# The odd layer split by stream: the context's half placed beside the first layer's gathers, with the last 16 of the 24 adaLN pieces of the second layer behind it

**Profiler page.** The page is one execution under the profiler, slowest core; times in us unless marked ns, Lnnn a source line. Parts: engine busy times, 40 slices in busy tenths (PEclk is TensorE's granted clock), DMA queues, the critical chain, the costliest instruction groups (busy, mean ns, idle before and its releaser), DMA issues.

```text
span 3371.9 us, 28914 instructions
## 1 busy us (share of the span) xinstructions
PE 2709.5 (80%) x9388; PEld 1468.9 (44%) x9388; DVE 1954.4 (58%) x4583; ACT 703.0 (21%) x1643; POOL 1763.6 (52%) x1667
## 2 busy tenths in 40 slices
PE   8888887898899999777777997676665767777777
PEld 5556453454555333222223645575565622222222
DVE  1335548777564655666652365678753466666653
ACT  2221222333121211222222222111110122222221
POOL 1003658777676776777774000233210277777775
PEclk9999999999999999999999898887777899999999
DMA  7345989999999999999998120000003499999998
GB/s 299 125 144 208 369 324 351 355 355 346 411 394 386 411 412 411 409 409 409 408 408 311 69 75 13 1 1 1 1 1 112 134 370 407 408 407 378 405 406 336
DMA packets 243667, 942.62 MB, mean 280 GB/s; under 512 B 28416, under 2 KB 28864, under 8 KB 228544
## 3 DMA queue, kind: packets, MB, share of 16 engines
q0 software_dynamic: 223472, 809.16, 61.9%
q1 hardware_dynamic: 20048, 131.62, 10.3%
HBM read 939.52 MB, written 1.15 MB: 279 GB/s over the span
## 4 chain that ended last, share of the span: by engine, by line
PE 45%; DMA 18%; POOL 15%; DVE 11%; issue 8%; ACT 3%; SPq 0%; DVEq 0%; ACTq 0%; POOLq 0%
POOL big L1197 15%; PE bank L1377 15%; DMA big<-in_peer_v_dram,big 15%; PE bank L970 5%; PE bank L1511 4%; PE bank L388 3%; PE bank L515 3%; DMA big<-in_peer_u_dram,big 2%; PE bank L1126 2%; PE bank L902 2%; DVE big L1935 1%; PE bank L776 1%; DMA big<-mods_scratch 1%; DVE big L1995 1%; PE bank L1793 1%
## 5 line engine op out<-in xcount | busy, mean ns | idle before, releaser
L1377 PE MATMUL bank<-big 128*128 128x512 f32 x3072 | 1479.9, 615 | 377.5 <-DMA big<-in_peer_v_dram,big 259.9
L1309 DVE SCALAR_TENSOR_TENSOR big<-big 128x1024 f32<-128x1024 f32 x768 | 937.5, 1222 | 605.6 <-DMA big<-in_peer_u_dram,big 603.5
L1377 PEld LDWEIGHTS bank<-big 128*128 128x128 f32 x3072 | 541.4, 191 | 1223.7 <-DMA big<-in_peer_v_dram,big 646.1
L1197 POOL DMA_INDIRECT big<-in_peer_u_dram,big x768 | 811.7, 1057 | 384.9 <-issue 231.1
L1197 POOL DMA_INDIRECT big<-in_peer_v_dram,big x768 | 822.9, 1071 | 335.5 <-PE bank L1377 182.7
L1343 ACT ACTIVATE big<-fix,big 128x128 f32<-128x128 f32 x768 | 268.4, 394 | 594.8 <-PE bank L1377 502.1
L1951 POOL TENSOR_TENSOR big<-big 128x512 f32<-128x512 f32 x40 | 54.4, 1364 | 517.6 <-ACT big L1825 454.4
L388 PE MATMUL bank<-big,cs 128*2 128x256 f32 x768 | 179.4, 388 | 18.2 <-DMA big<-in_wstream_dram 13.2
L970 PE MATMUL bank<-big 128*128 128x256 f32 x768 | 173.6, 385 | 1.7 <-ACT big L1086 1.0
L970 PEld LDWEIGHTS bank<-big 128*128 128x128 f32 x768 | 148.2, 194 | 29.9 <-issue 10.1
L1511 PE MATMUL bank<-big 128*128 128x512 f32 (+1 forms) x384 | 145.6, 534 | 6.2 <-ACT big L1558 6.2
(11 more groups left out here) (316 smaller groups left out, 2837.6 us busy)
## 6 DMA issues: line engine op xcount, KB each, us to landing
big<-in_wstream_dram SPq DMA_DIRECT2D x116, 1024.0 KB, 7.9
big<-in_peer_u_dram,big POOLq DMA_INDIRECT x768, 6.9
big<-in_peer_v_dram,big POOLq DMA_INDIRECT x768, 6.9
big<-mods_scratch POOLq DMA_DIRECT2D x7, 512.0 KB, 6.0
big<-mods_scratch SPq DMA_DIRECT2D x5, 512.0 KB, 16.0
big<-in_c_dn_dram SPq DMA_DIRECT2D x1, 1216.0 KB, 5.2
R<-in_ctx_in_dram SPq DMA_DIRECT2D x1, 1024.0 KB, 9.6
R<-in_x_dram SPq DMA_DIRECT2D x1, 1024.0 KB, 7.7
```

What stands on the lines that cost most here:

```text
L1197: nc.gpsimd.indirect_dma_start(ring[:, m % RING, :], None, tab(l, which), bass.IndirectOffsetOnAxis(idx[:, g % 4, k:k + 1], 0)).then_inc(l ...
L1309: nc.vector.scalar_tensor_tensor(out=uring[:, m % RING, :], in0=uring[:, m % RING, :], scalar=1.0, in1=hts[t // 2 if l == 0 else 0][:, t % ...
L1377: last = nc.tensor.matmul(yb[half][:, :], diag[:, m % DIAG, :], vring[:, m % RING, half * 512:(half + 1) * 512], start=(h == 0 and k_ == 0 ...
```

**Timings so far.**

| | before |
|---|---|
| median of 3 runs | 3362.5 us |
| lowest, highest | 3362.17, 3363.98 us |
| the profiled execution | 3373.7 us, span 3371.9 us |
| TensorE, VectorE busy | 2709.5 us (80%), 1954.4 us (58%) |
| ScalarE, GpSimd busy | 703.0 us (21%), 1763.6 us (52%) |
| mean granted TensorE clock | 0.936 |
| moved by DMA | 942.62 MB, mean 280 GB/s |

**Reference program.**

```python
def reference(x, ctx, ...):                      # 256 tokens of x, 256 of ctx, D = 1024, float32, two layers
    for l in range(2):
        mx, mc = adaLN(l, c), adaLN(l, c_ctx)    # silu(c) @ ada_w[l] + ada_b[l], six vectors each
        hx = _rms(x) * (1 + mx[1]) + mx[0]
        hc = _rms(ctx) * (1 + mc[1]) + mc[0]
        if l % 2 == 0: ox, oc = _even_mixer(hx, hc, ...)     # attention, two kinds of heads
        else:          ox, oc = _odd_mixer(hx, hc, ...)      # gated delta rule
        x = x + mx[2] * ox
        x = x + mx[5] * _peer(_rms(x) * (1 + mx[4]) + mx[3], ...)
        if l == 0:
            ctx = ctx + mc[2] * oc
            ctx = ctx + mc[5] * _peer(_rms(ctx) * (1 + mc[4]) + mc[3], ...)
    return x

def _odd_mixer(hx, hc, ...):     # 8 heads of 128, chunks of 64 tokens
    qx, kx, vx, zx, gx, bx = _dn_project(hx, ...)   # matmul, 5-tap conv over tokens, silu, l2 norm, gates
    qc, kc, vc, zc, gc, bc = _dn_project(hc, ...)
    for d, rev in enumerate((False, True)):
        o_c, s_c = _dn_direction(qc, kc, vc, gc[d], bc[d], 0, rev)     # of the context only s_c is used
        o_x, _   = _dn_direction(qx, kx, vx, gx[d], bx[d], s_c, rev)   # per chunk: triangular solve, then a scan
    return _dn_out(o_x of both directions, zx, ...)

def _peer(h, ...):               # per token and head: top 16 of 16384 rows
    act = gelu(u_tab[e] . h);  return sum(gate * act * v_tab[e])
```

**Change tried.** The odd mixer becomes a function of the stream. The context's part (norm, 16 projection blocks for 256 tokens, four inverses, four scans of 4 chunks, which leave a state in SBUF) becomes side work of the PEER of layer 0, from slot 274 on, when the context's residual is done; VectorE does there what GpSimd does for x. Behind the last slot stays the part of x: 24 blocks for 256 tokens, and two lanes, each with an inverse and a scan of 4 chunks that starts from the stored state. Of the adaLN pieces of layer 1, 8 stay ahead of the context's half and 16 come behind it. The 8 weight pieces of k and v are loaded twice. Both streams' halves yield at each step, and side work that is left after the last slot is run there.

```diff
 def weave(main, side, rate):
 
+
     due = 0.0
     for slot, _ in enumerate(main):
         while side is not None and due <= slot:
             w = next(side, None)
             if w is None:
                 side = None
+            elif w < 0:
+                due = max(due, -w)
             else:
                 due += w / rate
-    assert side is None
+    if side is not None:
+        for _ in side:
+            pass
...
         F = Feed(front_slots, f_ld, ada(0, 0, 8) + [W_EVIN + i for i in (6, 7, 0, 1, 2, 3, 4, 5)] + ada(0, 8, 20) + run(W_EVOUT, 4) + run(W_WQ[0], 8))
-        GF = Feed(side_slots, g_ld, ada(0, 20, 24) + [W_EVIN + i for i in (6, 7, 0, 1, 2, 3, 4, 5)] + run(W_EVOUT, 4) + run(W_WQ[0], 8) + ada(1, 0, 24))
+        GF = Feed(side_slots, g_ld, ada(0, 20, 24) + [W_EVIN + i for i in (6, 7, 0, 1, 2, 3, 4, 5)] + run(W_EVOUT, 4) + run(W_WQ[0], 8) + ada(1, 0, 8) + run(W_DNIN + 4, 8) + ada(1, 8, 24))
         H = Feed(dn_slots, h_ld, run(W_DNIN, 16) + run(W_DNOUT, 4) + run(W_WQ[1], 8))
...
-                r_ready.give(ins) if t == NT - 1 else dv(ins)
+                r_ready.give(ins) if t in (CTX_TILES - 1, NT - 1) else dv(ins)
...
+            for k_ in range(TOPK):
+                yield
...
+        def blocks_of(s):
+            return list(range(8, 24)) if s == 0 else list(range(24))
+
+        def root_at(s):
+            return 16 if s == 0 else 24
+
...
+        def pe_odd_project(s, feed):
+            o = O[s]
+            blocks = blocks_of(s)
+            nc.tensor.wait_ge(pa.free, pa.opened)
             nc.tensor.wait_ge(d_ld, 16)
             b = pa.open(nc.tensor)
-            for t in AT:
+            for r in range(2):
                 for kk in range(KD):
-                    last = nc.tensor.matmul(b[:, t * 32:(t + 1) * 32], hT[:, kk, t * P:(t + 1) * P], wab[:, kk, :],
+                    last = nc.tensor.matmul(b[:, r * 32:(r + 1) * 32], o.hT[:, kk, r * P:(r + 1) * P], wab[:, kk, :],
                                             start=(kk == 0), stop=(kk == KD - 1))
             pa.close(last)
-            for i in range(26):
-                if i == 9:
-                    log_decay_sums()
-                if i < 24:
-                    cb = i % 2
-                    if cb == 0:
-                        j, w = H.get(nc.tensor, W_DNIN + i // 2)
-                    a = XW if i < 8 else 0
+            yield PROJ_W
+            for q in range(len(blocks) + 3):
+                if q < len(blocks):
+                    i = blocks[q]
+                    if i % 2 == 0:
+                        j, w = feed.get(nc.tensor, W_DNIN + i // 2)
                     b = pa.open(nc.tensor)
                     for kk in range(KD):
-                        last = nc.tensor.matmul(b[:, a:TOK], w[:, kk, cb * P:(cb + 1) * P], hT[:, kk, a:TOK],
+                        last = nc.tensor.matmul(b[:, 0:XW], w[:, kk, (i % 2) * P:(i % 2 + 1) * P], o.hT[:, kk, :],
                                                 start=(kk == 0), stop=(kk == KD - 1))
                     pa.close(last)
-                    if cb == 1:
-                        H.used[j] = (pa.full, pa.closed)
...
+                    if i % 2:
+                        feed.used[j] = (pa.full, pa.closed)
...
+            if s:
+                for c in range(4):
+                    j, w = feed.get(nc.tensor, W_DNIN + 12 + c)
+                    for r in range(2):
+                        b = pa.open(nc.tensor)
+                        for kk in range(KD):
+                            last = nc.tensor.matmul(b[:, 0:WCH], o.hT[:, kk, r * P:(r + 1) * P], w[:, kk, :],
+                                                    start=(kk == 0), stop=(kk == KD - 1))
+                        pa.close(last)
+                    feed.used[j] = (pa.full, pa.closed)
+                mark["projected", s] = pa.closed
+            norm_ready.take(nc.tensor)
...
+        def pe_inv(s, i, gp):
+            o, b_, dq = O[s], O[s].L[i], O[s].dq[i]
+            cols = [slice((2 * gp + hh) * P, (2 * gp + hh + 1) * P) for hh in range(2)]
...
+            for li in range(1, LAST + 1):
+                level_ready.take(nc.tensor)
+                if s:
+                    block_ready.take(nc.tensor)
                 b = pa.open(nc.tensor)
-                operand_ready.take(nc.tensor)
                 for v in range(4):
-                    last = nc.tensor.transpose(b[:, v * P:(v + 1) * P], LCm[:, i, v, :], ident)
+                    last = nc.tensor.matmul(b[:, v * P:(v + 1) * P], b_.CT[:, v, :], b_.Xc[:, v, :], start=True, stop=True)
                 pa.close(last)
-                if x_pair:
-                    for r in range(2):
+                mark["reach", s, gp, li] = pa.closed
+                job = pa.opened
+                yield INV_W
+                nc.tensor.wait_ge(pa.free, job)
+                if li < LAST:
+                    b = dq.open(nc.tensor)
+                    for v in range(4):
+                        last = nc.tensor.matmul(b[:, v * P:(v + 1) * P], b_.XTo[:, v, :], b_.Pm[:, v, :], start=True, stop=True)
+                    dq.close(last)
+                b = dq.open(nc.tensor)
+                for v in range(4):
+                    last = nc.tensor.matmul(b[:, v * P:(v + 1) * P], b_.Pm[:, v, :], b_.XTo[:, v, :], start=True, stop=True)
+                dq.close(last)
+                yield 2 * INV_W
+                yield INV_W
...
+        def pe_scan(s, i, gp):
+            o, b_, sc = O[s], O[s].L[i], O[s].sc[i]
+            S = Sall[:, gp]
+            nc.tensor.wait_ge(pa.free, mark["rhs", s, gp])
+            for n in range(4):
+                s_ready.take(nc.tensor)
+                b = sc.open(nc.tensor)
+                for u in range(4):
+                    r, c = chunk_of(n, u % 2)
+                    rows = slice(c * CH, (c + 1) * CH)
+                    last = nc.tensor.matmul(b[rows, u * P:(u + 1) * P], b_.w[:, r, u, rows], S[:, u, :], start=True, stop=True)
+                sc.close(last)
+                yield SCAN_W
+                yield SCAN_W
+                vn_ready.take(nc.tensor)
+                if s:
                     b = pa.open(nc.tensor)
                     for u in range(4):
-                        last = nc.tensor.matmul(b[:, u * P:(u + 1) * P], kbm[i][:, r, u, :], XTu[i][:, r, u, :], start=True, stop=True)
+                        r, c = chunk_of(n, u % 2)
+                        rows = slice(c * CH, (c + 1) * CH)
+                        nc.tensor.matmul(b[rows, u * P:(u + 1) * P], b_.qdT[:, r, u, rows], S[:, u, :], start=True, stop=False)
+                        last = nc.tensor.matmul(b[rows, u * P:(u + 1) * P], b_.AT[:, r, u, rows], o.vn[i][:, u, :], start=False, stop=True)
                     pa.close(last)
-                    if x_pair:
-                        b = pa.open(nc.tensor)
...
+                b = sc.open(nc.tensor)
                 for u in range(4):
-                    t, c = chunk_of(n, u % 2)
-                    r = slice(c * CH, (c + 1) * CH)
...
+                    r, c = chunk_of(n, u % 2)
+                    a = (2 * gp + u // 2) * P
+                    last = nc.tensor.matmul(b[:, u * P:(u + 1) * P], o.k[:, r, a:a + P], o.vns[i][n % 2][:, u, :], start=True, stop=True)
+                sc.close(last)
+                mark["scanned", s, gp] = (sc.full, sc.closed)
+                yield SCAN_W
+                yield SCAN_W
...
+        def side_by_side(*parts):
+
+            parts = list(parts)
+            while parts:
+                ws = []
+                for p in list(parts):
+                    w = next(p, None)
+                    if w is None:
+                        parts.remove(p)
+                    else:
+                        ws.append(w)
+                if ws:
+                    yield max(ws)
+
+        def groups_ctx(inv, scan):
+            yield from inv(0, 0, 0)
+            for gp in range(1, NG):
+                yield from side_by_side(inv(0, 0, gp), scan(0, 0, gp - 1))
+            yield from scan(0, 0, NG - 1)
+
+        def groups_x(inv, scan):
+            yield from side_by_side(inv(1, 0, 0), inv(1, 1, 1))
+            yield from side_by_side(inv(1, 0, 2), scan(1, 0, 0), inv(1, 1, 3), scan(1, 1, 1))
+            yield from side_by_side(scan(1, 0, 2), scan(1, 1, 3))
+
+
+        def pe_odd(s, feed):
+            yield from pe_odd_norm(s)
+            yield from pe_odd_project(s, feed)
+            yield from (groups_x if s else groups_ctx)(pe_inv, pe_scan)
+            if s == 0:
+                oc.sc[0].drain(nc.tensor)
+                oc.dq[0].drain(nc.tensor)
+
...
+        def pool_odd():
             nc.gpsimd.wait_ge(norm_ready.sem, norm_ready.made)
-            nc.gpsimd.wait_ge(d_ld, 16)
-            for gp in range(NG):
...
+            for pair in ((0, 1), (2, 3)):
+                lanes = [pool_inv(i, gp) for i, gp in enumerate(pair)]
+                for _ in zip(*lanes):
+                    pass
+
...
```

(201 more changed lines are left out.)

1066 lines of the change are left out of this document (522 added, 544 removed).

**Predicted.** Gathers pace the first PEER's plain slots, TensorE those with context work; the mixer waits along an engine chain. Some 295 us off less 145 given back nets 150, so 3212 us; predicted 3210, between 3130 and 3300.

**After the run.** Run time went down by 4.2%.

The changed kernel took 3225.0 us (median of four runs, 3221.2 to 3230.9) against 3363.2 us before: a ratio of 0.9583, with a 95% interval of 0.9558 to 0.9609, about 140 us faster.

The account below looks back on a forecast made before the run.

Parts of the forecast that it names:

- What comes off behind the last slot: Odd mixer behind the first PEER: about 225 us off inverses and scans, 60 off projection, 10 off norm and gates; some 295 us.
- 475 us for inverses and scans: Odd mixer before the change: inverses and scans take 82 + 338 + 55 us by the profile.
- 250 us for half the tokens in two lanes: Mixer after: first pair of inverses near 90 us, inverses beside scans near 120, last scans near 35.
- Norm and projection were to lose 70 us: Mixer's 198 us projection: 16 blocks lose half their columns, about 60 us; norm and gates give 10.
- What is given back in the first PEER: First PEER: 135 us more from slots with context work, 10 for one adaLN wait; together some 145 us.
- 3.3 us for 180 slots: First PEER: estimated slot time with the context's half, against 2.55 us paced by gathers; 135 us more.
- which engine sets the slot: First PEER slots with context work: TensorE needs 3.1 us, above the gathers' 2.55; VectorE about 2.8.
- The step from 3.1 to 3.3 us a slot: First PEER: in-order waits raise TensorE's 3.1 us a slot to an estimated 3.3.
- the wait for a late adaLN piece: First PEER: one wait for the first adaLN piece behind the context's scan adds 10 us.
- The adaLN pieces behind the context's half: First PEER: the adaLN pieces cost much the same wherever they stand, apart from one 10 us wait.
- The way to the other side: Context's inverse stalls in-order queues and 8-block rings: 4.3 us a slot, 315 us over 180 slots, 3385 us; slower: 0.07.

**Why the prediction was right, and the step that was off.**

**The main cause.** The kernel is 4.2% faster because the context's half of the odd mixer, 364 us when it stood by itself behind the last slot, costs only 156 us beside the gathers of the first PEER. Behind the last slot the mixer shrank from 716.9 us for all tokens to 416.5 us for x alone; the first PEER grew from 1839.5 to 1995.6 us. With the context's half moved back behind the last slot the kernel took 3432.7 us, 208 us more than the changed one and 2% more than before, so the hiding is the whole gain and the new form of the mixer none of it: unhidden, the two halves are 417 and 364 us long, 64 us more than the mixer for all tokens.

**What comes off behind the last slot: forecast 295 us, measured 300.** The forecast took 475 us for inverses and scans from the profile before and 250 us for half the tokens in two lanes; it was 256 us (109, 116 and 31 us for the three parts, against 90, 120 and 35). Norm and projection were to lose 70 us, and they lost 71, from about 231 to 160. The last 10 us lie between the end of the 475 us in the kernel before and its output. The projection shrank with its columns: TensorE was busy 187.5 of 198 us there before and 128.6 of 141 after. That two lanes of one stream do for the inverses what pairs of tiles did before fits the 256 us, but no run isolates it.

**What is given back in the first PEER: forecast 145 us, measured 156.** The direction held: slots without side work are paced by the gathers at 2.55 us, and side work that asks for more than the gaps stretches them. Between 1195 and 1840 us VectorE got through 184 blocks, 3.5 us a slot, against 3.3 us for 180 slots in the forecast. By that count alone the stretching is 175 us; what brought the end of the PEER back to 156 is not resolved. With the inverses and scans left out the first PEER ended 114 us earlier, so these are the greater part of the price.

**The step that was off: which engine sets the slot.** The forecast put TensorE first, at 3.1 us a slot, and VectorE at 2.8, from 200 and 190 us of context work. From the start of the context's half to the end of the first PEER TensorE was busy 173 us more than in the same stretch before (525.99 to 698.83), and VectorE 202 us more (378.27 to 579.84). Beside the inverses that is 2.9 us a slot on TensorE and 3.0 on VectorE, in slots of 3.55 us: the order is turned, the two are almost even, and the half microsecond on top is waits between them. In the chain of waits there, the work that ended last followed back, some 199 us lie on TensorE and 182 on VectorE. VectorE waited no more for gathers (148.8 us of such waits between 1400 and 1840 us before), and GpSimd waited 48.5 us for it to free a block of the u ring, which it did not do between 1400 and 1800 us before; it still waited 40.5 us for TensorE as well. With 44 us of VectorE work added to the context's inverses the first PEER ended 34.5 us later; with 37 us of TensorE work added 8.9 us later; with both 31.5 us later. So added VectorE time is the dearer, with two reservations: each figure is of one execution, and TensorE's granted clock rose with the TensorE work (0.94 to 0.96) and fell with the VectorE work (to 0.90), so that a part of either cost may be the clock's.

**What was luck.** The step from 3.1 to 3.3 us a slot was put on for in-order waits by estimate and not from a row. The measured 3.5 needed more of it, 0.5 us on top of the busier engine. The sum came out within 11 us of the forecast because errors of opposite sign met: the TensorE work was set too high (200 us against 173), the wait for a late adaLN piece too (10 us against 4.0), and some 19 us of the stretching came back by a way that no step had; the allowance for waits was too low. The gain was foreseen for the right reason, its size to 10 us in part by luck.

**The adaLN pieces behind the context's half.** The forecast was that their place matters little, but for one wait of 10 us for the first late piece. That wait was 4.0 us. With all pieces ahead the kernel took 3214.4 us, 0.955 of the kernel before against 0.958, with intervals that overlap. So putting two thirds of them behind neither made nor cost a difference that these runs can tell; if there is one, it is some 10 us in favour of the order with all of them ahead.

**The way to the other side.** The forecast's worst case, 4.3 us a slot from stalled in-order queues, did not come: the 440 us beside the inverses ran at 3.55 us a slot, and the longest wait of the gathers for VectorE was 5.3 us.

The Trainium skill's page "Perfetto Trace Analysis" says under "Optimization Strategy" that where a kernel has regimes in which different engines are the most contended, interleaving the regimes may improve it. The traces agree: DMA moved 409 GB/s in plain slots and 1 GB/s in the groups of the mixer, and the 208 us between the kernels with and without the interleaving are what it is worth here.

**What to carry to other kernels.**

A stage that waits along a chain between engines can be cheap to hide beside one that waits for transfers, even where the second looks busy: here 364 us cost 156. Price it by each engine's free time per slot, for every engine and not only for the busiest of the plain slots, because the side work's mix decides which one fills up first (TensorE had the higher share in plain slots, 154.8 of 200 us against 135.4 for VectorE, and with the side work VectorE had the higher one, 373.9 of 440 against 364.0). Then add for waits, which here took the slot from 3.0 us of the busier engine to 3.55. To learn which engine it is, add a known amount of work to each and then to both: what does not add up was hidden. Read the cost at the end of the stage that was loaded and not from the whole time, and look at the granted clock of each run, which the added work can move.

**What the runs showed of the hardware.**

**Some VectorE multiplies take twice as long while GpSimd multiplies.** Lines 1815 and 1816 make the same VectorE operations for both streams. Beside the gathers, where GpSimd only issues transfers (changed kernel, 1400 to 1840 us, by form):

```profile
L1815 DVE TENSOR_TENSOR big<-big 128x512 f32<-128x512 f32 x20 | 13.8, 692 | 0.7
L1816 DVE TENSOR_TENSOR big<-big 128x512 f32<-128x512 f32 x20 | 13.8, 688 | 0.0
```

In the part of x, where GpSimd runs multiplies of its own (2156 to 2412 us):

```profile
L1816 DVE TENSOR_TENSOR big<-big 128x512 f32<-128x512 f32 x20 | 21.3, 1067 | 0.0
...
L1815 DVE TENSOR_TENSOR big<-big 128x512 f32<-128x512 f32 x20 | 15.6, 778 | 0.7
```

The same 128x512 multiply took 688 ns on average in one place and 1067 ns in the other. With the context's half alone behind the last slot, where neither gathers nor GpSimd work run beside it, the two lines took 692 and 685 ns, so it is not the gathers that make the difference. The average of 1067 ns hides two kinds. By the timeline each of these multiplies in the part of x took either 0.68 to 0.69 us or 1.46 to 1.75 us, and every long one ran while a GpSimd multiply was under way, though not every meeting of the two made a long one. At 2205.28 us it did (start, duration):

```profile
2202.76 0.68 DVE L1816 TENSOR_TENSOR big<-big 128x512 f32<-128x512 f32 x1
...
2204.74 1.75 POOL L1914 TENSOR_TENSOR big<-big 128x512 f32<-128x512 f32 x1 [3.80 <-PE bank L1727]
2205.28 1.75 DVE L1816 TENSOR_TENSOR big<-big 128x512 f32<-128x512 f32 x1
```

Operations with one operand in PSUM kept their time, also where they met a GpSimd multiply (line 1893: 682 and 684 ns). The Trainium skill's page "Perfetto Trace Analysis", section "Optimizing Scalar/DVE Operations", states that GpSimd and VectorE share an SBUF read port, so that moving work between them might not help; these rows agree with it. What it is worth here was not isolated.

**TensorE's clock beside other work.** The context's half alone ran at a mean granted clock of 0.73 of full speed, so in part at 1.2 and in part at 2.4 GHz; the stretch with its inverses beside the PEER matmuls had 0.94. The Trainium skill's page "TensorE: Matmul & The Clock Gate", section "Part 1: The HAM clock gate (the "warmup" mystery)", states that the gate follows how busy the array has recently been; the two stretches, busy for 243 of 360 us and 364 of 440 us, agree with that. The chain's own matmuls gained by it: one group of 128x128 ones in its inverses took 365 ns on average alone (first line) and 292 ns beside the PEER (second line):

```profile
L1727 PE MATMUL bank<-big 128*128 128x128 f32 x160 | 32.4, 365 | 41.5 <-DVE big L1816 41.5
...
L1727 PE MATMUL bank<-big 128*128 128x128 f32 x160 | 23.4, 292 | 9.9 <-DVE big L1816 9.6
```
